# Adding b_v in a decoder layer's v projection: a TensorE matmul of three bf16 parts in place of VectorE's addition

## The chip, the cores and the metric

One Trainium2 chip. The kernel runs on 8 cores, each with one of the 8 sequences of the batch and all weights; the cores don't talk to each other. The metric is the device time in microseconds of the slowest core, and of several runs the median.

## What is computed

A decoder layer with two parallel token mixers over x of 2048 x 1024 per core. The change lies in the second mixer, the spatial gating unit. Of the reference, what matters:

```python
h = jnp.einsum('bsd,dn->bsn', x, w_in[l]) + b_in[l]
c_q, c_kv, k_pe, z_a, u, v, z_b, g_a, g_b = split_columns(h)
...
def spatial_gating(u, v, ln_g, ln_b, w_s, b_s):
    u = jax.nn.gelu(u)
    v = layer_norm(jax.nn.gelu(v), ln_g, ln_b)
    # in chunks of 128 tokens: mixed = tril(w_s) @ v + b_s
    return u * mixed
...
y_b = spatial_gating(u, v, ...) * jax.nn.silu(z_b)
```

v has 512 columns, and b_v is its part of b_in: one number per column of v. Around it stand latent attention (8 heads), two sigmoid gates, an output projection and a layer norm.

## The kernel before

The kernel is written engine by engine (`sync`, `pool`, `tensor`, `scalar`, `vector`), each a fixed list of instructions; semaphores named after the writing engine (`p_` TensorE, `a_` ScalarE, `v_` VectorE, `g_` GpSimd, `d_` DMA) order them. An engine takes its list strictly in turn, so a wait holds everything behind it on that engine.

Stages in order: latents and rotary tables; queries, keys and values of the attention for four blocks of 512 tokens (`tc`); **the v stage**, on which the change lies; the gates z_b and u of the gating unit and its mixing (`mixed`), for four column groups `p` and four blocks `tc`; z_a; attention; the merge; the output rows.

The v stage has 16 tiles `t` of 128 tokens by 512 columns. It is laid out with tokens in the partitions, so that the layer norm's sums run along a row; b_v varies along the row too, and can't be a per-partition bias of ScalarE as the biases of the other projections are. A tile goes through these steps:

- TensorE, L793: eight matmuls into one of six PSUM banks (`VT`); from tile 4 on it waits until the addition of tile t - 6 has read the bank (`v_v1`).
- VectorE, L1241: adds `bvb`, b_v copied to all 128 partitions by a DMA, and writes the sum to one of four SBUF buffers `vt`. It waits for the matmuls (`p_v`) and until the scaled write of tile t - 4 has read that buffer (`a_nv`).
- ScalarE, L1033: gelu in place.
- VectorE, L1249, L1253, one tile behind: mean and variance. GpSimd, L574, L576: the inverse root. VectorE, L1260, two tiles behind: minus mean times scale.
- ScalarE, L1038, three tiles behind: the scaled write to `vn`, in bf16.

At step 2 of its loop VectorE also makes eight row sums (L1231). Behind the last tiles in ScalarE's list come the first z_b outputs (`zb_out`, L1026); TensorE goes on without a pause to z_b of blocks 0 to 2, u of blocks 0 to 2, z_b of block 3 and u of block 3 (`project`, L651), each group eight matmuls. z_b of block 3 takes the bank of block 0 and waits for its output (L1026); u of block 3 waits in the same way for L1053. z_b needs ScalarE's silu table and u its gelu table, so `table` (L1019) loads one between them.

On GpSimd the query rotations (`query_rope`, L533 and L535, four pairs) and casts of weights (L506) come before and within the v stage. SP sends each rotated pair on (`scatter_q`, L435), and behind the last of them the gate weights (`load`, L420); b_v is loaded at L445.

Of the kernel before, what the change touches and what calls it, by code (L numbers as in the profile page):

```python
# [8 lines left out]
BF16 = mybir.dt.bfloat16  # L9
I32 = mybir.dt.int32  # L10
AF = mybir.ActivationFunctionType
ALU = mybir.AluOpType
# [139 lines left out]
def build():  # L152
# [20 lines left out]
    out = nc.dram_tensor("out", [S_, D_], F32, kind="ExternalOutput").ap()  # L173

    with ExitStack() as st:
# [4 lines left out]
        def sem(name):  # L180
            return st.enter_context(nc.semaphore(name))


        xTb = sb("xTb", [128, 8, S_], BF16)
# [22 lines left out]
        ps = st.enter_context(nc.psum_tensor("ps", [128, 8, 512], F32))  # L207
# [31 lines left out]
        Rw = ZA[:, 4096:6144].rearrange("p (j n) -> p j n", j=4)  # L239
        SQ = ZA[:, 6144:8192].rearrange("p (j n) -> p j n", j=4)  # L240
        rp = ang + [SQ[:, 2, :]]
        bvb = SQ[:, 1, :]
        vn = ZA[:, 0:4096].bitcast(BF16).rearrange("k (t f) -> k t f", t=16)
        vt = [ZA[:, 4096 + i * 512:4608 + i * 512] for i in range(4)]
        za = ZA[:, :].rearrange("p (c n) -> p c n", c=4)
# [33 lines left out]
        def ring(i):  # L279
            k = i % NRING  # L280
            return wbf[:, k * 1024:(k + 1) * 1024].rearrange("p (c n) -> p c n", c=8)


        d_pos, d_col, d_cst, d_bv, d_one, d_kpe, d_rot, d_ln = (sem(n) for n in (
            "d_pos", "d_col", "d_cst", "d_bv", "d_one", "d_kpe", "d_rot", "d_ln"))
        d_st = [sem("d_st%d" % i) for i in range(NEARLY)]
# [17 lines left out]
            "a_exp", "a_ln", "a_rd", "a_m", "a_sq", "a_c"))  # L304
        v_rope, v_rw, v_zero, v_one, v_cn, v_kpe, v_k, v_vv, v_qn, v_qx, v_b2 = (sem(n) for n in (
            "v_rope", "v_rw", "v_zero", "v_one", "v_cn", "v_kpe", "v_k", "v_vv", "v_qn", "v_qx", "v_b2"))
        v_v1, v_st, v_ag, v_mix, v_yb, v_max, v_nm, v_nt, v_o, v_m, v_r, v_mean, v_g, v_b = (sem(n) for n in (
            "v_v1", "v_st", "v_ag", "v_mix", "v_yb", "v_max", "v_nm", "v_nt", "v_o", "v_m", "v_r", "v_mean", "v_g", "v_b"))


        pieces = []
# [184 lines left out]
        def pool(e):  # L496
# [62 lines left out]
            for i in range(NE + 2, NE + 4):  # L559
                cast(i)  # L560
            query_rope(2)
            query_rope(3)


# [80 lines left out]
        def tensor(e):  # L645
# [135 lines left out]
            for t in range(16):  # L781
                b = VT[t % 6]
                if t < 2:
                    w.wait_ge(a_k, 12 + t + 1)
                    w.wait_ge(v_k, 12 + t + 1)
                elif t == 2:
                    w.wait_ge(a_vv, 8)
                elif t == 3:
                    w.wait_ge(v_vv, 8)
                else:  # L790
                    w.wait_ge(v_v1, t - 5)
                for dk in range(8):
                    i = e.matmul(ps[:, b, :], lhsT=xTb[:, dk, t * 128:(t + 1) * 128], rhs=wV[:, dk, :],  # L793
                                 start=dk == 0, stop=dk == 7)
                i.then_inc(p_v, 1)
                if t == 2:
                    w.wait_ge(a_k, 16)
                    w.wait_ge(v_k, 16)
                    w.wait_ge(g_const, 8)
                    for b in range(2):  # L800
                        e.matmul(ps[:, b, :], lhsT=onesb[:, :], rhs=wsb[:, b * 512:(b + 1) * 512], start=True,
                                 stop=True).then_inc(p_b2, 1)


            def mixed(p, tc):
                w.wait_ge(a_nv, 16)
                w.wait_ge(v_v1, 16)
                w.wait_ge(v_mix, 4 * p + tc - 1)
                for k in range(4):
                    for half in range(2):  # L810
                        g = 2 * p + half
                        i = e.matmul(ps[64 * half:64 * half + 64, 6 + tc % 2, k * 128:(k + 1) * 128],
                                     lhsT=vn[:, 4 * tc + k, g * 64:(g + 1) * 64], rhs=wsb[:, g * 128:(g + 1) * 128],
                                     start=True, stop=True)
                i.then_inc(p_mix, 1)

            w.wait_ge(v_b2, 8)
            for p in range(4):
                w.wait_ge(g_cast, g_in[2 * p])
                w.wait_ge(g_cast, g_in[2 * p + 1])  # L820

                for what, tc in (("zb", 0), ("zb", 1), ("zb", 2), ("u", 0), ("u", 1), ("u", 2), ("zb", 3), ("u", 3)) if p == 0 else (
                        ("zb", 0), ("zb", 1), ("zb", 2), ("zb", 3), ("u", 0), ("u", 1), ("u", 2), ("u", 3)):
                    n = 4 * p + tc
                    if what == "zb":
                        if p:
                            mixed(p - 1, tc)
                        if n == 2:
                            w.wait_ge(v_v1, V_DONE[2])
                        w.wait_ge(a_zb, n - 2)  # L830
                        project(ring(2 * p), tc, ps[:, n % 3, :]).then_inc(p_zb, 1)
                    else:
                        if n < 3:
                            w.wait_ge(v_v1, V_DONE[3 + n])
                        w.wait_ge(a_u, n - 2)
                        project(ring(2 * p + 1), tc, ps[:, 3 + n % 3, :]).then_inc(p_u, 1)
            for tc in range(NT):
# [103 lines left out]
        def scalar(e):  # L941
# [87 lines left out]
            for s_ in range(19):  # L1029
                if s_ < 16:  # L1030
                    t = s_
                    w.wait_ge(v_v1, t + 1)
                    e.activation(out=vt[t % 4], in_=vt[t % 4], func=AF.Gelu_apprx_tanh).then_inc(a_v, 1)  # L1033
                if s_ >= 3:
                    t = s_ - 3
                    st6, mv, rs, nmr = vstat[t % 4]
                    w.wait_ge(v_nv, t + 1)
                    e.activation(out=vn[:, t, :], in_=vt[t % 4], func=AF.Identity, bias=nmr, scale=rs).then_inc(a_nv, 1)  # L1038
                if s_ >= 16:
                    zb_out(s_ - 16)  # L1040
# [68 lines left out]
        def vector(e):  # L1109
# [122 lines left out]
                                           scalar=sg_b[rows, p:p + 1], in1=bias2[rows, p, :], op0=ALU.mult,  # L1232
                                           op1=ALU.add).then_inc(v_b2, 1)

            w.wait_ge(d_bv, 16)
            for s_ in range(19):
                if s_ < 16:
                    t = s_
                    w.wait_ge(p_v, t + 1)
                    w.wait_ge(a_nv, t - 3)  # L1240
                    e.tensor_tensor(out=vt[t % 4], in0=ps[:, VT[t % 6], :], in1=bvb, op=ALU.add).then_inc(v_v1, 1)  # L1241
                if s_ == 2:
                    row_sums()
                if 1 <= s_ < 17:
                    t = s_ - 1
                    st6, mv, rs, nmr = vstat[t % 4]
                    w.wait_ge(a_v, t + 1)
                    w.wait_ge(v_ag, t - 3)
                    e.bn_stats(out=st6, in_=vt[t % 4]).then_inc(v_st, 1)  # L1249
                    w.wait_ge(v_st, t + 1)  # L1250
                    w.wait_ge(v_nv, t - 3)
                    w.wait_ge(g_rs, 2 * (t - 3))
                    e.bn_aggr(out=mv, in_=st6).then_inc(v_ag, 1)  # L1253
                if 2 <= s_ < 18:
                    t = s_ - 2
                    st6, mv, rs, nmr = vstat[t % 4]
                    w.wait_ge(v_ag, t + 1)
                    w.wait_ge(g_rs, 2 * t + 2)
                    w.wait_ge(a_nv, t - 3)
                    e.scalar_tensor_tensor(out=nmr, in0=mv[:, 0:1], scalar=-1.0, in1=rs, op0=ALU.mult,  # L1260
                                           op1=ALU.mult).then_inc(v_nv, 1)
# [202 lines left out]
```

## Time and profile before

| | us |
|---|---|
| median of 3 runs | 721.67 |
| lowest and highest run | 718.62, 722.24 |
| profiled execution, its own time | 721.56 |
| its span, slowest core (core 5) | 720.0 |
| spans of the 8 cores | 714.4 to 720.0 |
| busy on core 5: TensorE, VectorE, ScalarE, GpSimd | 650.3, 409.8, 398.3, 258.3 |

The span runs from the first to the last instruction on a core; the execution's own time is 1.6 us longer. Busy times are sums over all stages, and a stage's limit is to be read from its own rows: which wait ends last there. TensorE's matmuls are pipelined: one of 512 columns is shown with 0.38 us while the next starts 0.22 us after it.

### The profile page before, as it was taken

How to read it: one execution, taken by the hardware profiler on the slowest of the kernel's cores; microseconds unless marked ns; L12 is line 12 of the kernel's file. 1: busy time of each engine (PE TensorE's matmuls, PEld its weight loads, DVE VectorE, ACT ScalarE, POOL GpSimd, SP SyncE). 2: the span in 40 equal slices, each digit the busy share in tenths (PEclk: the TensorE clock that was granted, in tenths of full speed). 3: DMA queues.
4: the chain of work that ended last, by engine and by line, in shares of the span. 5: the costliest groups of instructions: out<-in, count | busy, mean ns of one | idle time of the engine just before them, and what ended most of it. 6: DMA issues, size and time to landing. Idle time of an engine off the chain costs nothing.

```text
span 720.0 us, 11444 instructions; the slowest of 8 cores (714.4 to 720.0 us)
## 1 busy us (share of the span) xinstructions
PE 650.3 (90%) x3210; PEld 287.4 (40%) x3210; DVE 409.8 (57%) x658; ACT 398.3 (55%) x684; POOL 258.3 (36%) x260
## 2 busy tenths in 40 slices
PE   3798979969989988999999999889999999999993
PEld 0233333424434544444444343324444444444441
DVE  4656768733344578888888888702222222224776
ACT  0456774574542378887778888873222222223664
POOL 3754233525540124121111111002544344353986
PEclk9999999989998999999999999989999999999998
DMA  8983134301312000010000000000653334510634
GB/s 256 280 258 88 29 98 110 118 1 59 89 60 59 30 1 1 2 61 1 2 1 1 2 1 1 2 1 0 205 173 126 138 121 146 175 60 30 234 147 176
DMA packets 26637, 60.15 MB, mean 84 GB/s; under 512 B 3152, under 2 KB 14928, under 8 KB 26448
## 3 DMA queue, kind: packets, MB, share of 16 engines
q1 hardware_dynamic: 26144, 58.96, 25.5%
q8 instruction: 29, 0.48, 0.3%
q10 hardware_dynamic: 432, 0.45, 0.2%
q14 instruction: 32, 0.26, 0.1%
HBM read 48.85 MB, written 8.39 MB: 79 GB/s over the span
## 4 chain that ended last, share of the span: by engine, by line
PE 74%; ACT 8%; issue 7%; DVE 6%; DMA 3%; POOL 1%; DVEq 0%; SPq 0%; ACTq 0%; POOLq 0%
PE ps L651 28%; PE ps L885 9%; PE ps L936 8%; PE ps L850 7%; PE ps L898 7%; PE ps L924 4%; PE ps L920 4%; ACT tmp L1075 3%; DMA wst<-w_lat 2%; PE ps L666 2%; ACT ZA L1038 2%; DVE ZA L1241 1%; DMA wst<-w_v 1%; PE ps L888 1%; PE ps L853 1%
## 5 line engine op out<-in xcount | busy, mean ns | idle before, releaser
L651 PE MATMUL ps<-xTb,wbf 128*128 128x512 bf16 x896 | 208.9, 386 | 11.4 <-ACT tmp L1026 3.6
L1075 ACT ACTIVATE tmp<-ps 128x512 bf16<-128x512 f32 (+1 forms) x320 | 159.8, 531 | 42.0 <-PE ps L885 19.9
L651 PEld LDWEIGHTS ps<-xTb,wbf 128*128 128x128 bf16 x896 | 86.9, 99 | 116.6 <-issue 18.5
L885 PE MATMUL ps<-qT,kT 97*128 97x512 bf16 (+1 forms) x320 | 111.7, 354 | 16.8 <-ACT tmp L1075 12.7
L1291 DVE TENSOR_REDUCE mx<-ps 128x2 f32<-128x1024 f32 x96 | 113.6, 1215 | 4.6 <-PE ps L850 2.6
L898 PE MATMUL ps<-tmp,Vp 128*128 128x512 bf16 (+1 forms) x320 | 105.1, 353 | 0.2
L1315 DVE SCALAR_TENSOR_TENSOR Vp<-Vp,ps 128x512 f32<-128x512 f32 x32 | 22.0, 687 | 126.6 <-PE ps L924 126.6
L850 PE MATMUL ps<-kT,qT 96*128 96x512 bf16 (+2 forms) x320 | 89.8, 349 | 2.4 <-DVE mx L1291 2.2
L601 POOL TENSOR_TENSOR tmp<-tmp,ZA 128x512 f32<-128x512 f32 x16 | 20.2, 1266 | 192.6 <-ACT tmp L1084 192.6
L1295 DVE TENSOR_REDUCE mx<-ps 128x1 f32<-128x128 f32 (+3 forms) x128 | 56.7, 484 | 35.8 <-PE ps L853 35.2
L1092 ACT ACTIVATE Vp<-ps,bmh 128x512 f32<-128x512 f32 x32 | 22.0, 687 | 86.0 <-PE ps L651 86.0
L613 POOL TENSOR_TENSOR kT<-Vp 128x512 bf16<-128x512 f32 x32 | 40.6, 1267 | 80.5 <-DVE Vp L1317 80.5
L885 PEld LDWEIGHTS ps<-qT,kT 97*128 97x128 bf16 x320 | 30.9, 97 | 95.0 <-issue 84.1
L936 PE MATMUL ps<-qT,kT 128*128 128x512 bf16 x256 | 55.4, 379 | 0.0
L506 POOL CAST wbf<-wst 128x1024 bf16<-128x1024 f32 x36 | 37.5, 1050 | 39.5 <-PE ps L651 35.1
L1095 ACT ACTIVATE Vp<-ps,bmh 128x512 f32<-128x512 f32 x32 | 22.0, 687 | 33.3 <-PE ps L651 33.3
L850 PEld LDWEIGHTS ps<-kT,qT 96*128 96x128 bf16 x320 | 29.5, 98 | 24.0 <-issue 7.5
L898 PEld LDWEIGHTS ps<-tmp,Vp 128*128 128x128 bf16 x320 | 30.9, 99 | 17.4 <-issue 1.6
L936 PEld LDWEIGHTS ps<-qT,kT 128*128 128x128 bf16 x256 | 25.0, 98 | 30.2
L642 POOL TENSOR_TENSOR xTb<-xTb,Vp 128x1024 f32<-128x1024 f32 x15 | 35.4, 2362 | 0.0
L1309 DVE COPY tmp<-ps 64x512 f32<-64x512 f32 x32 | 21.9, 684 | 20.4 <-PE ps L898 19.9
L924 PE MATMUL ps<-YB,wbf 128*128 128x512 bf16 x128 | 32.9, 379 | 0.0
(142 smaller groups left out, 854.9 us busy)
## 6 DMA issues: line engine op xcount, KB each, us to landing
wst<-w_g SPq DMA_DIRECT2D x36, 512.0 KB, 4.4
out<-xTb SPq DMA_DIRECT2D x15, 512.0 KB, 2.7
wst<-w_o SPq DMA_DIRECT2D x8, 512.0 KB, 6.2
qT<-x SPq DMA_DIRECT2D x8, 512.0 KB, 5.5
wst<-xTc SPq DMA_DIRECT2D x7, 512.0 KB, 8.3
qT<-xTc SPq DMA_DIRECT2D x6, 512.0 KB, 10.4
wst<-w_v SPq DMA_DIRECT2D x4, 512.0 KB, 7.0
qT<-nmT SPq DMA_DIRECT2D x128, 0.2 KB
```

The costliest lines, as they stand in the source:

```text
L506: e.tensor_copy(out=dst, in_=s_).then_inc(g_cast, 1)
L613: e.tensor_tensor(out=mg[:, m, ts(tc)], in0=TA[it % 3], in1=TB[it % 3], op=ALU.add).then_inc(g_add, 1)
L642: e.tensor_tensor(out=rr[(t - 1) % NR], in0=rr[(t - 1) % NR], in1=lnB, op=ALU.add).then_inc(g_o, 1)
L651: i = e.matmul(dst, lhsT=lhsT[:, dk, :], rhs=xTb[:, dk, ts(tc)], start=dk == 0, stop=dk == 7)
L850: j = e.matmul(ps[:, b + k, 0:wide], lhsT=qT[0:96, h, t * 128:(t + 1) * 128], rhs=kT[0:96, h, seg * 512:seg * 512 + wide], start=True, sto ...
L885: i = e.matmul(ps[:, slot % 2, c0:512], lhsT=kT[0:97, h, j * 128:(j + 1) * 128], rhs=qT[0:97, h, c * 512 + c0:(c + 1) * 512], start=True, ...
L898: e.matmul(ps[:, 2 + u % 2, c0:512], lhsT=V4[:, j, v0:v0 + 128], rhs=PT[slot % NP][:, c0:512], start=j == 0, stop=j == 4 * c + 3).then_inc ...
L924: i = e.matmul(ps[:, b + 3, :], lhsT=wab[:, 4 + p, :], rhs=ybT[:, p, ts(tc)], start=p == 0, stop=p == 3)
L936: i = e.matmul(ps[:, b + half, :], lhsT=mg[:, kc, t * 128:(t + 1) * 128], rhs=wOut[:, kc, half * 512:(half + 1) * 512], start=kc == 0, sto ...
L1075: e.activation(out=PT[slot % NP][:, c0:512], in_=ps[:, slot % 2, c0:512], func=AF.Exp, scale=QSCALE).then_inc(a_exp, 1)
L1291: e.tensor_reduce(out=mx[u % 2][:, 2 * i:2 * i + 2, seg], in_=ps[:, b:b + 2, :], axis=X, op=ALU.max).then_inc(v_max, 1)
L1295: e.tensor_reduce(out=mx[u % 2][:, 2 * i + k, seg:seg + 1], in_=ps[:, b + k, 0:128 * (2 * i + k + 1)], axis=X, op=ALU.max).then_inc(v_max, 1)
```

## The change

b_v is written as a sum of three bf16 numbers, each taking what the one before it leaves. GpSimd makes them from `bvb` in six new instructions between its third and its fourth query rotation: in `brows`, partitions 64 to 95 hold the first part, 32 to 63 the second, 0 to 31 the third, and `ones32` holds 1/32 everywhere. A ninth matmul per tile, of 96 rows, adds the 32 copies of each part times 1/32 to the tile in PSUM. VectorE's addition is gone; ScalarE's gelu reads PSUM and writes `vt`, so it now waits for the matmuls and for its own scaled write of tile t - 4, and the bank is free for TensorE after the gelu (`a_v` in place of `v_v1`).

```diff
-        bvb = SQ[:, 1, :]
+        bvb, brest = SQ[:, 1, :], SQ[:, 0, :]
+        brows, ones32 = SQ[:, 3, 0:256].bitcast(BF16), SQ[:, 3, 256:320].bitcast(BF16)
...
             query_rope(2)
+
+            w.wait_ge(v_cn, 16)
+            w.wait_ge(d_bv, 16)
+            e.memset(ones32, 1.0 / 32).then_inc(g_bv, 1)
+            e.tensor_copy(out=brows[:, :], in_=bvb).then_inc(g_bv, 1)
+            w.wait_ge(g_bv, 2)
+            e.tensor_tensor(out=brest[0:64, :], in0=bvb[0:64, :], in1=brows[0:64, :], op=ALU.subtract).then_inc(g_bv, 1)
+            w.wait_ge(g_bv, 3)
+            e.tensor_copy(out=brows[0:64, :], in_=brest[0:64, :]).then_inc(g_bv, 1)
+            w.wait_ge(g_bv, 4)
+            e.tensor_tensor(out=brest[0:32, :], in0=brest[0:32, :], in1=brows[0:32, :], op=ALU.subtract).then_inc(g_bv, 1)
+            w.wait_ge(g_bv, 5)
+            e.tensor_copy(out=brows[0:32, :], in_=brest[0:32, :]).then_inc(g_bv, 1)
             query_rope(3)
...
-                    w.wait_ge(v_v1, t - 5)
+                    w.wait_ge(a_v, t - 5)
                 for dk in range(8):
-                    i = e.matmul(ps[:, b, :], lhsT=xTb[:, dk, t * 128:(t + 1) * 128], rhs=wV[:, dk, :],
-                                 start=dk == 0, stop=dk == 7)
-                i.then_inc(p_v, 1)
+                    e.matmul(ps[:, b, :], lhsT=xTb[:, dk, t * 128:(t + 1) * 128], rhs=wV[:, dk, :],
+                             start=dk == 0, stop=False)
+                w.wait_ge(g_bv, 6)
+                e.matmul(ps[:, b, :], lhsT=ones32[0:96, :], rhs=brows[0:96, :], start=False, stop=True).then_inc(p_v, 1)
...
-                    w.wait_ge(v_v1, t + 1)
-                    e.activation(out=vt[t % 4], in_=vt[t % 4], func=AF.Gelu_apprx_tanh).then_inc(a_v, 1)
+                    w.wait_ge(p_v, t + 1)
+                    w.wait_ge(a_nv, t - 3)
+                    e.activation(out=vt[t % 4], in_=ps[:, VT[t % 6], :], func=AF.Gelu_apprx_tanh).then_inc(a_v, 1)
...
-            w.wait_ge(d_bv, 16)
             for s_ in range(19):
-                if s_ < 16:
-                    t = s_
-                    w.wait_ge(p_v, t + 1)
-                    w.wait_ge(a_nv, t - 3)
-                    e.tensor_tensor(out=vt[t % 4], in0=ps[:, VT[t % 6], :], in1=bvb, op=ALU.add).then_inc(v_v1, 1)
```

Three more waits of TensorE, in `mixed` and ahead of z_b and u, change from `v_v1` to `a_v` in the same way.

On GpSimd, ahead of the v stage, the rows before are these (L533 and L535 are the pairs of a query rotation, the CAST is of a v weight, L574 and L576 belong to tile 0 of the stage):

```order
L506 CAST YB<-wst 128x1024 x2
L533 TENSOR_TENSOR wbf<-tmp 128x512
L535 TENSOR_TENSOR wbf<-tmp,ZA 128x512
L533 TENSOR_TENSOR wbf<-tmp 128x512
L535 TENSOR_TENSOR wbf<-tmp,ZA 128x512
L574 TENSOR_SCALAR small<-small 128x1
L576 TENSOR_TENSOR small<-small,nhalf 128x1
```

and after:

```order
L508 CAST YB<-wst 128x1024 x2
L535 TENSOR_TENSOR wbf<-tmp 128x512
L537 TENSOR_TENSOR wbf<-tmp,ZA 128x512
L567 MEMSET ZA 128x128
L568 CAST ZA<-ZA 128x512
L570 TENSOR_TENSOR ZA<-ZA 64x512
L572 CAST ZA<-ZA 64x512
L574 TENSOR_TENSOR ZA<-ZA 32x512
L576 CAST ZA<-ZA 32x512
L535 TENSOR_TENSOR wbf<-tmp 128x512
L537 TENSOR_TENSOR wbf<-tmp,ZA 128x512
```

The six new instructions stand between the third and the fourth rotation.

On TensorE, from the last values of the attention (L759) to the gate matmuls (L651), the rows before:

```order
L759 MATMUL ps<-YB,tmp 128x512 x4
L793 MATMUL ps<-YB,xTb 128x512 x24
L801 MATMUL ps<-wsb,onesb 128x512 x2
L793 MATMUL ps<-YB,xTb 128x512 x104
L651 MATMUL ps<-xTb,wbf 128x512 x64
```

and the first of them after, the pair of eight and one going on to tile 15:

```order
L774 MATMUL ps<-YB,tmp 128x512 x4
L808 MATMUL ps<-YB,xTb 128x512 x8
L811 MATMUL ps<-ZA 128x512
L808 MATMUL ps<-YB,xTb 128x512 x8
L811 MATMUL ps<-ZA 128x512
L808 MATMUL ps<-YB,xTb 128x512 x8
L811 MATMUL ps<-ZA 128x512
L817 MATMUL ps<-wsb,onesb 128x512 x2
```

Each tile has one matmul more, with both operands in ZA, where `ones32` and `brows` lie; nothing else moved.

## Rows read from the trace of the kernel before

**Rows 1.** The page's first line.

```profile
span 720.0 us, 11444 instructions; the slowest of 8 cores (714.4 to 720.0 us)
```

**Rows 2.** Chain of waits in order of time: start us, us, what. V stage.

```profile
124.44 0.81 ACT ZA L1038
...
148.89 0.81 ACT ZA L1038
```

**Rows 3.** Timeline, one tile: start us, us, engine, line, operation [idle before <-releaser].

```profile
131.11 0.80 ACT L1038 ACTIVATE ZA<-ZA,small 128x512 bf16<-128x512 f32 x1
...
132.01 0.69 DVE L1241 TENSOR_TENSOR ZA<-ps,ZA 128x512 f32<-128x512 f32 x1 [0.43 <-ACT ZA L1038]
...
132.80 0.63 ACT L1033 ACTIVATE ZA<-ZA 128x512 f32<-128x512 f32 x1 [0.89 <-DVE ZA L1241]
133.33 0.80 ACT L1038 ACTIVATE ZA<-ZA,small 128x512 bf16<-128x512 f32 x1
```

**Rows 4.** Timeline, TensorE's matmuls from the v stage to the gates.

```profile
111.92 6.03 PE L793 MATMUL ps<-YB,xTb 128*128 128x512 bf16 x24
...
118.21 22.61 PE L793 MATMUL ps<-YB,xTb 128*128 128x512 bf16 x104
140.66 10.52 PE L651 MATMUL ps<-xTb,wbf 128*128 128x512 bf16 x48
154.76 3.31 PE L651 MATMUL ps<-xTb,wbf 128*128 128x512 bf16 x8 [3.58 <-ACT tmp L1026]
161.46 3.37 PE L651 MATMUL ps<-xTb,wbf 128*128 128x512 bf16 x8 [3.39 <-ACT tmp L1053]
...
165.10 1.90 PE L651 MATMUL ps<-xTb,wbf 128*128 128x512 bf16 x8
```

**Rows 5.** Windows: us, busy by engine, granted clock (PEclk), DMA share, GB/s.

```profile
148.00:150.00 2.00, 2.00 (x11) 0.94 (x10) 1.40 (x5) 1.33 (x2) 0.56 (x3) 1.00 0.00 0
...
162.00:164.00 2.00, 2.00 (x7) 0.61 (x5) 0.00 (x0) 0.47 (x1) 2.00 (x3) 0.50 0.03 8
```

**Rows 6.** Timeline, TensorE in the attention, weights of 97 and 128 rows.

```profile
303.17 0.38 PE L885 MATMUL ps<-qT,kT 97*128 97x512 bf16 x1
303.40 0.38 PE L898 MATMUL ps<-tmp,Vp 128*128 128x512 bf16 x1
...
303.37 0.10 PEld L898 LDWEIGHTS ps<-tmp,Vp 128*128 128x128 bf16 x1
```

**Rows 7.** Timeline, ScalarE between z_b and u.

```profile
158.87 1.28 ACT L1019 ACT_TABLE_LOAD   x1
...
161.78 0.69 ACT L1053 ACTIVATE ZA<-ps,col 128x512 f32<-128x512 f32 x1
```

**Rows 8.** Timeline, GpSimd and SP ahead of and in the v stage.

```profile
93.41 0.33 SPq L445 DMA_DIRECT2D ZA<-b_v  x1
...
105.29 1.26 POOL L535 TENSOR_TENSOR wbf<-tmp,ZA 128x512 bf16<-128x512 f32 x1
...
110.29 1.26 POOL L533 TENSOR_TENSOR wbf<-tmp 128x512 bf16<-128x512 f32 x1 [3.74 <-DMA qT<-wbf]
...
113.49 13.70 SPq L420 DMA_DIRECT2D wst<-w_g  x4
...
119.43 1.04 POOL L506 CAST wbf<-wst 128x1024 bf16<-128x1024 f32 x1
```

**Rows 9.** GpSimd's groups by form: line, operation, count | busy us, mean ns.

```profile
L515 POOL CAST YB<-kT 128x512 bf16<-128x512 f32 x1 | 0.8, 799 | 0.0
...
L522 POOL MEMSET onesb<- 128x128 bf16 x1 | 0.2, 205 | 0.4 <-POOLq L153 0.4
```

**Rows 10.** Timeline, TensorE on core 1: z_b, u, and the next z_b.

```profile
151.58 3.57 PE L651 MATMUL ps<-xTb,wbf 128*128 128x512 bf16 x8 [4.44 <-ACT tmp L1026]
158.54 3.57 PE L651 MATMUL ps<-xTb,wbf 128*128 128x512 bf16 x8 [3.39 <-ACT tmp L1053]
...
162.61 2.76 PE L651 MATMUL ps<-xTb,wbf 128*128 128x512 bf16 x8
```

More of the change, by code:

```diff
@@ L281, in ring @@
             return wbf[:, k * 1024:(k + 1) * 1024].rearrange("p (c n) -> p c n", c=8)
+        g_bv = sem("g_bv")
         d_pos, d_col, d_cst, d_bv, d_one, d_kpe, d_rot, d_ln = (sem(n) for n in (
@@ L306, in build @@
             "v_rope", "v_rw", "v_zero", "v_one", "v_cn", "v_kpe", "v_k", "v_vv", "v_qn", "v_qx", "v_b2"))
-        v_v1, v_st, v_ag, v_mix, v_yb, v_max, v_nm, v_nt, v_o, v_m, v_r, v_mean, v_g, v_b = (sem(n) for n in (
-            "v_v1", "v_st", "v_ag", "v_mix", "v_yb", "v_max", "v_nm", "v_nt", "v_o", "v_m", "v_r", "v_mean", "v_g", "v_b"))
+        v_st, v_ag, v_mix, v_yb, v_max, v_nm, v_nt, v_o, v_m, v_r, v_mean, v_g, v_b = (sem(n) for n in (
+            "v_st", "v_ag", "v_mix", "v_yb", "v_max", "v_nm", "v_nt", "v_o", "v_m", "v_r", "v_mean", "v_g", "v_b"))
         pieces = []
@@ L806, in mixed @@
                 w.wait_ge(a_nv, 16)
-                w.wait_ge(v_v1, 16)
+                w.wait_ge(a_v, 16)
                 w.wait_ge(v_mix, 4 * p + tc - 1)
@@ L828, in tensor @@
                         if n == 2:
-                            w.wait_ge(v_v1, V_DONE[2])
+                            w.wait_ge(a_v, V_DONE[2])
                         w.wait_ge(a_zb, n - 2)
@@ L833, in tensor @@
                         if n < 3:
-                            w.wait_ge(v_v1, V_DONE[3 + n])
+                            w.wait_ge(a_v, V_DONE[3 + n])
                         w.wait_ge(a_u, n - 2)
```

## The prediction

> **What bounds the kernel now.** I read the chain of waits first, in order of time, and looked for lines of the edited loop in it. Most of the span of 720.0 us [rows 1] lies on TensorE there, but between 124 and 149 us the chain runs through ScalarE: the scaled write of tile t (L1038) stands in it 12 times, from 124.44 to 148.89 us [rows 2], so 24.45 / 11 = 2.22 us from tile to tile. The timeline shows why [rows 3]: ScalarE's L1038 frees a `vt` buffer (0.80 us), VectorE's addition L1241 begins 0.10 us later and takes 0.69, ScalarE's gelu L1033 begins 0.10 us after that, and 0.53 us later the next L1038 starts. 0.80 + 0.10 + 0.69 + 0.10 + 0.53 = 2.22. The loop crosses between two engines twice a tile, and the addition the change removes lies in the loop.
>
> TensorE is not in this loop. It goes through the v matmuls without a break, 104 of them in 22.61 us or 0.217 us each, then through 48 gate matmuls, and only at 151.18 us does it stop, for 3.58 us, on ScalarE's gate output (L1026), which stands in ScalarE's queue behind the last tiles [rows 4]. After that stall eight matmuls (z_b, sequence block 3) take 3.31 us; eight of the same kind take 1.90 at 165.10 [rows 4]. The granted clock is 1.00 in 148:150 and 0.50 in 162:164 [rows 5], the upper and the lower of the two levels (2.4 and 1.2 GHz). Then comes a second stall of 3.39 us, on L1053, and eight matmuls of u, block 3, in 3.37 us [rows 4].
>
> So what the stage costs the kernel is read on TensorE from 111.92 to 161.46 us, not from the 2.22 us loop itself: two stalls and two slow groups, and only the first stall comes from the tail of the loop.
>
> **The change part by part.** *Added to TensorE, on the path.* 16 matmuls of 512 columns with 96 rows. Price 0.217 each [rows 4]; a matmul with a 97-row weight is followed by the next one after 0.23 us, one of 128 rows after 0.22 [rows 6], so fewer rows cost neither more nor less. 16 x 0.217 = 3.48 us. A bound from the other side: nothing below 0.217 is to be had for 512 columns; above, the whole 0.38 us of an unpipelined one and its 0.10 us weight load [rows 6] (third rival).
>
> *Removed from VectorE and the loop.* 16 additions of 0.69 us [rows 3]. What is late next? ScalarE alone needs 0.80 + 0.10 (its own signal) + 0.69 for a gelu that reads PSUM (nearest row: gelu of u from PSUM, L1053, 0.69 [rows 7]; 0.63 from SBUF) = 1.59 us a tile at most, 1.33 if they overlap as the 0.53 of rows 3 does. VectorE keeps the statistics; they and the addition fit into 2.22 us now, so without its 0.69 they need 1.53 at most. TensorE's nine matmuls need 9 x 0.217 = 1.96 us. So TensorE becomes the slowest of the stage and the others follow it. ScalarE then finishes its last gelu just behind TensorE's last tile, near 144.5 us, and the first gate output near 148.5 (gelu, two scaled writes, a table load of 1.28 [rows 7], the gate).
>
> *What this does to the first stall.* TensorE's 48 gate matmuls now end at 151.18 + 3.48 = 154.66 us. The gate output is there some 6 us earlier, so the stall of 3.58 is gone, and the next group follows in the pipeline, 0.16 us before its predecessor's end (0.38 taken, 0.22 apart): it starts at 154.50 instead of 154.76. That is only 0.26 us: **the added matmuls use up the stall they remove.** What is gained on top is the clock: without the stall the group runs in 1.90 us and not in 3.31, 1.41 us less.
>
> *The second stall stays.* It is a chain within itself: z_b of block 3 ends, ScalarE puts it out, loads the gelu table (158.87, 1.28 us [rows 7]) and puts out u of block 0, and only then may TensorE write the bank of u, block 3 [rows 4]. All of it shifts by the same amount. I take the u group at the 3.37 us it has now.
>
> *GpSimd's preparation, six new instructions between its second-last and last query rotation.* That place is idle now: the rotation ends at 105.29 + 1.26 = 106.55 us and the last one waits for a DMA until 110.29 [rows 8]. Prices: the memset 0.21, a cast of 512 columns 0.80 [rows 9], a subtraction as the rotation's 1.26 [rows 8], five hand-overs of 0.10 [rows 3]: 0.21 + 3 x 0.80 + 2 x 1.26 + 0.50 = 5.63 us, so ready at 112.2. Lower bound, the casts at half of the 1.04 us for 1024 columns [rows 8]: 4.8, ready at 111.4. Upper bound, all six at 1.27 and hand-overs of 0.20: 8.6, ready at 115.2. The load of b_v is issued at 93.41 [rows 8], 13 us ahead, so I price its wait at nothing. TensorE asks for the rows first at the ninth matmul of tile 0: of its 24 matmuls from 111.92 to 117.95 the last 16 are 0.216 apart, so the ninth place is at 114.33. Slack 2.1 us; at the upper bound a stall of 0.9 us.
>
> *What is queued behind it on GpSimd and SP.* The last query rotation moves from 110.29 to 112.3, and with it SP's last scatter and the weight loads behind it, from 113.49 to about 115.5; the first cast of a gate weight moves from 119.43 to 121.4 at most [rows 8]. TensorE needs that weight at 144 us. GpSimd's next scale factor has to wait for VectorE's row sums anyway. Priced at nothing; the cover is the 6 us that ScalarE is ahead at the first gate output.
>
> *Sum.* -3.58 - 0.16 - 1.41 + 3.48 = -1.67 us. The profiled execution took 721.56 us with a span of 720.0 [rows 1] and stands 0.1 below the median of 721.67. 721.56 - 1.67 = **719.9 us**. Everything behind 161 us is set relative to TensorE (casts wait for its groups, loads for the casts), so I let the shift through whole.
>
> **The rivals.** *One: the clock comes back altogether.* With one stall in place of two the u group might run at the upper level: 3.37 - 1.90 = 1.47 less, 718.4. Against it: a stall of 3.39 remains, and where another core had a similar stall it ran at the lower level behind it [rows 5, 10]. 12%.
>
> *Two: the lower level lasts longer.* On core 5 the second slow group was 3.37 us and the next was back at speed; on core 1 that group took 3.57 and the next still 2.76 [rows 10], together 0.20 + 0.86 = 1.06 us more, which puts the sum at 721.0. Which of the two a core gets isn't decided by anything that the change touches. 18%. The same rows give the opposite case: core 1's first stall was 4.44 us, so a core like that gains 0.86 more from losing it, and if both slow groups go as well, over 5 us. As the slowest core: 5%, near 717.
>
> *Three: the ninth matmul breaks the stream, slower than before.* Its weights are another tile's, loaded between groups of eight. If the load didn't hide and the matmul didn't overlap, it would cost 0.38 + 0.10 = 0.48 us, 16 x 0.48 = 7.7 in place of 3.48: 724.1. The change loses from 0.217 + 1.67 / 16 = 0.32 us per added matmul on. Against it: the v matmuls each load other weights and still come 0.217 apart, and where 97-row and 128-row weights alternate, a load runs at 303.37 inside the matmul of 303.17 [rows 6]. 5%. The Trainium skill (TensorE: Matmul & The Clock Gate, section The mechanism) says that a weight load overlaps a running matmul only if the two use different row groups; rows 0 to 95 and 0 to 127 share three of four, so by it each added matmul would show its load, 16 x 0.10 = 1.6 us, and the time would be 721.5. The rows of this trace go against that rule.
>
> *Four: ScalarE doesn't get ahead* (its wait on its own last write, or PSUM, costs what the addition did). Then the first gate output comes at the old time, TensorE arrives at 154.5 and waits 0.3 us, at the upper clock: -1.41, or 720.2. That is the forecast again, so this half of the change hardly matters to the time.
>
> **How the numbers follow.** The forecast, with rival four in it, has 60%; one 12%, two 18%, the large gain 5%, three 5%. The shown runs lie from 718.62 to 722.24, so a median may be off by about 1 us. The range goes from 717.5 (718.4 less 0.9) to 722.2 (721.2 plus 1.0), which takes in the 0.9 us of a late GpSimd and leaves out the ends of three and of the large gain. About 0.5%, 3.6 us, is what a measurement can tell from no change. Faster by more needs the large gain or rival one with a lucky median, 9%; slower by more needs rival three and then some, 3%; the rest, 88%, is within.
>
> **What the profile after would show.** The v matmuls near 0.217 us each, nine a tile, with no wait on GpSimd at the first ninth; ScalarE's scaled writes about 1.96 us apart; no stall of TensorE before z_b, block 3, and that group in 1.9 us; one stall of 3.4 us before u, block 3, with the clock at 0.50 behind it. The forecast is wrong if the added matmuls are over 0.25 us each, if GpSimd's rows come after 114.3, or if the u group runs in 1.9 us.

## The result, and the profile after

The changed kernel takes 717.73 us (median; 714.58 the lowest) against 721.07 for the kernel before, run beside it: ratio 0.9948, 95% interval 0.9931 to 0.9966. A second set of runs gave 717.93 against 722.52, ratio 0.994 (0.9917 to 0.9963). So the change gains about 0.5%, some 4 us, where the prediction had 1.67. Runs in which the cores of one half of the chip ran longer at a lower clock are left out of all ratios and means.

Since the slowest core isn't the same one in every execution, a second number is used below: the **mean core span**, the mean of the spans of all 8 cores over the runs of a kernel. It is 717.6 to 718.0 for the kernel before in every comparison, and 713.1 and 713.6 for the changed one.

The first lines of the page after, where core 0 is the slowest:

```profile
span 715.0 us, 11468 instructions; the slowest of 8 cores (710.2 to 715.0 us)
...
PE 647.3 (91%) x3226; PEld 287.1 (40%) x3226; DVE 403.5 (56%) x642; ACT 397.3 (56%) x684; POOL 261.8 (37%) x266
```

The cores lie from 710.2 to 715.0 us, where they lay from 714.4 to 720.0 [rows 1]: it is not one core that gained. TensorE's timeline on core 0, from the first ninth matmul to the mixing (start us, us, engine, line, operation, idle before and what ended it), answers to [rows 4]:

```profile
114.23 0.38 PE L811 MATMUL ps<-ZA 96*128 96x512 bf16 x1
...
142.14 1.89 PE L808 MATMUL ps<-YB,xTb 128*128 128x512 bf16 x8
143.86 0.38 PE L811 MATMUL ps<-ZA 96*128 96x512 bf16 x1
144.08 12.25 PE L666 MATMUL ps<-xTb,wbf 128*128 128x512 bf16 x56
159.72 2.65 PE L666 MATMUL ps<-xTb,wbf 128*128 128x512 bf16 x8 [3.39 <-ACT tmp L1070]
...
162.87 2.49 PE L666 MATMUL ps<-xTb,wbf 128*128 128x512 bf16 x8
```

The ninth matmul at 143.86 is followed 0.22 us later by the next. z_b of blocks 0 to 2, u of blocks 0 to 2 and z_b of block 3 are now one piece, 56 matmuls in 12.25 us: the stall of 3.58 us is gone, and z_b of block 3 is no longer slow. The second stall, 3.39 us, stands as it was. The u group behind it took 2.65 us here. Core by core it differs; these are the same group on core 5 and on core 6:

```profile
158.32 1.89 PE L666 MATMUL ps<-xTb,wbf 128*128 128x512 bf16 x8 [3.40 <-ACT tmp L1070]
...
156.07 3.57 PE L666 MATMUL ps<-xTb,wbf 128*128 128x512 bf16 x8 [3.39 <-ACT tmp L1070]
```

The same stall, and once the group runs at the upper of the two levels of the clock (core 5, granted clock 1.00 from 156 to 160 us), once at the lower (core 6, 0.50). Before the change it was 3.37 us or more on the cores shown [rows 4, 10].

ScalarE on core 0, in the same columns, answers to [rows 3]:

```profile
139.05 0.80 ACT L1055 ACTIVATE ZA<-ZA,small 128x512 bf16<-128x512 f32 x1
140.50 0.60 ACT L1050 ACTIVATE ZA<-ps 128x512 f32<-128x512 f32 x1 [0.65 <-PE ps L811]
141.00 0.80 ACT L1055 ACTIVATE ZA<-ZA,small 128x512 bf16<-128x512 f32 x1
...
144.40 0.60 ACT L1050 ACTIVATE ZA<-ps 128x512 f32<-128x512 f32 x1 [0.65 <-PE ps L811]
...
147.71 0.69 ACT L1042 ACTIVATE tmp<-ps,col 128x512 f32<-128x512 f32 x1
```

From scaled write to scaled write it is now 141.00 - 139.05 = 1.95 us instead of 2.22, and in the later tiles, as in the two shown here, ScalarE waits 0.65 us for TensorE's ninth matmul: TensorE sets the pace. The gelu from PSUM takes 0.60 us. The first gate output comes at 147.71, 3.5 us after the end of TensorE's last tile (143.86 + 0.38).

GpSimd on core 0, from the first and the last of its six new instructions on, answers to [rows 8]:

```profile
106.66 0.21 POOL L567 MEMSET ZA<- 128x128 bf16 x1
...
110.88 0.60 POOL L576 CAST ZA<-ZA 32x512 bf16<-32x512 f32 x1
111.45 1.25 POOL L535 TENSOR_TENSOR wbf<-tmp 128x512 bf16<-128x512 f32 x1
...
118.72 1.04 POOL L508 CAST wbf<-wst 128x1024 bf16<-128x1024 f32 x1
```

The parts of b_v are ready at 111.48, 2.75 us before the first ninth matmul asks for them, and no wait shows there.

### The profile page after: what moved, and what is told of

It is laid out like the page before. It is cut to its first block, busy times and chain, and to the rows that moved or that the text cites. A ratio compares the mean times of both kernels' runs of the same rounds, so it can differ in the third digit from the quotient of the medians.

```text
span 715.0 us, 11468 instructions; the slowest of 8 cores (710.2 to 715.0 us)
## 1 busy us (share of the span) xinstructions
PE 647.3 (91%) x3226; PEld 287.1 (40%) x3226; DVE 403.5 (56%) x642; ACT 397.3 (56%) x684; POOL 261.8 (37%) x266
## 4 chain that ended last, share of the span: by engine, by line
PE 77%; ACT 6%; issue 6%; DMA 5%; DVE 5%; POOL 1%; DVEq 0%; SPq 0%; ACTq 0%; POOLq 0%
PE ps L666 29%; PE ps L901 9%; PE ps L952 8%; PE ps L866 7%; PE ps L914 6%; PE ps L808 4%; PE ps L940 4%; PE ps L936 4%; DMA wst<-xTc 4%; ACT tmp L1092 3%; PE ps L681 2%; DMA wst<-w_v 1%; PE ps L904 1%; ACT tmp L1098 1%; PE ps L869 1%
## 5 line engine op out<-in xcount | busy, mean ns | idle before, releaser
L666 PE MATMUL ps<-xTb,wbf 128*128 128x512 bf16 x896 | 206.4, 383 | 7.8 <-ACT tmp L1070 3.4
L901 PE MATMUL ps<-qT,kT 97*128 97x512 bf16 (+1 forms) x320 | 109.0, 345 | 18.6 <-ACT tmp L1092 14.5
L914 PE MATMUL ps<-tmp,Vp 128*128 128x512 bf16 (+1 forms) x320 | 102.7, 346 | 0.2
L936 PE MATMUL ps<-ZA,wbf 128*128 128x512 bf16 x128 | 32.8, 379 | 0.0
```

The lines of the kernel that those rows point to most:

```text
L666: i = e.matmul(dst, lhsT=lhsT[:, dk, :], rhs=xTb[:, dk, ts(tc)], start=dk == 0, stop=dk == 7)
L901: i = e.matmul(ps[:, slot % 2, c0:512], lhsT=kT[0:97, h, j * 128:(j + 1) * 128], rhs=qT[0:97, h, c * 512 + c0:(c + 1) * 512], start=True, ...
L914: e.matmul(ps[:, 2 + u % 2, c0:512], lhsT=V4[:, j, v0:v0 + 128], rhs=PT[slot % NP][:, c0:512], start=j == 0, stop=j == 4 * c + 3).then_inc ...
L936: e.matmul(ps[:, b + 2, :], lhsT=wab[:, p, :], rhs=ya(p, tc), start=p == 0, stop=p == 3)
```

## Where the time went, stage by stage

From the start of TensorE's first matmul of each stage to that of the next, mean of the 8 cores of a profiled execution (before, after and "new order": of two), in us. The kernels of the other columns are told of below.

| stage | before | after | matmul alone | before + idle matmuls | after, new order |
|---|---|---|---|---|---|
| v matmuls | 28.38 | 32.09 | 32.14 | 28.21 | 32.17 |
| z_b and u up to u, block 3 | 21.19 | 15.64 | 16.66 | 20.23 | 12.09 |
| u, block 3 | 3.35 | 2.44 | 2.95 | 1.82 | 1.82 |
| mixing, other groups | 53.11 | 53.46 | 53.20 | 52.70 | 52.74 |
| start of the scores | 37.77 | 37.46 | 37.86 | 37.70 | 38.11 |
| attention | 230.51 | 229.73 | 229.99 | 229.27 | 230.25 |
| sum | 374.31 | 370.82 | 372.80 | 369.93 | 367.18 |

The last two stages, the merge and the output rows, take 232.4 us in all five. After minus before: +3.71 in the v matmuls, 16 more of them; -5.55 up to u, block 3, of which 4.04 are the first stall and 1.50 z_b of block 3; -0.91 for the u group; +0.35; -0.31; -0.78; together -3.49. The first stall and the longer v stage nearly cancel (-0.33). What is gained beyond that, 3.2 us, lies in stages where TensorE does the same work in less time: z_b of block 3 and the u group at once, and the attention 100 to 300 us later.

## The experiments

Two questions: what each half of the change is worth (the matmul in place of the addition; ScalarE freed from VectorE's hand-over), and whether the gain is the shorter loop or TensorE's clock.

**The kernel before, again**, unchanged, sets the noise.

> The kernel before, unchanged, to see on all cores where its granted clock falls and how long its stages take a second time. If the low clock late in the attention (about 254 us and 464 us from the span's start, on five and six of eight cores in the first profile) belongs to the kernel, it is there again on most cores and the mean span is near 716.5 us. If it was chance, it shows on other cores or not at all and the mean span is 1 to 2 us shorter. The time itself within 0.3% of before either way.

Measured: 722.0 us, ratio 1.0002 (0.9988 to 1.0016), mean core span 717.7. Differences of under 0.15% can't be told from none.

**The matmul alone.** The ninth matmul runs, but its weights are zero; VectorE's addition and the gelu from SBUF are back, and TensorE waits for the addition (`v_v1`) again.

```diff
-            e.memset(ones32, 1.0 / 32).then_inc(g_bv, 1)
+            e.memset(ones32, 0.0).then_inc(g_bv, 1)
...
-                    w.wait_ge(p_v, t + 1)
-                    w.wait_ge(a_nv, t - 3)
-                    e.activation(out=vt[t % 4], in_=ps[:, VT[t % 6], :], func=AF.Gelu_apprx_tanh).then_inc(a_v, 1)
+                    w.wait_ge(v_v1, t + 1)
+                    e.activation(out=vt[t % 4], in_=vt[t % 4], func=AF.Gelu_apprx_tanh).then_inc(a_v, 1)
...
+                    w.wait_ge(p_v, t + 1)
+                    w.wait_ge(a_nv, t - 3)
+                    e.tensor_tensor(out=vt[t % 4], in0=ps[:, VT[t % 6], :], in1=bvb, op=ALU.add).then_inc(v_v1, 1)
```

> The ninth matmul and GpSimd's six instructions stay (the matmul adds zero), but VectorE's addition of b_v and the gelu from SBUF are put back: the change without its shortening of the loop. Theory one (TensorE's own line sets the time, the added matmuls only fill the first stall): the scaled writes are 2.2 us apart as before, the v matmuls end about 3.5 us later, the first stall of 3.6 to 4.4 us shrinks to 0 to 1 us, and z_b of block 3 runs at the upper clock; time 1.0 to 2.5 us below before, 719 us. Theory two (the loop over VectorE and ScalarE is what the change gains by): the 16 matmuls are a plain loss, 3.5 us above before, 724.5 us.

Measured: 720.98 us, ratio 0.9973 (0.9957 to 0.9989), mean core span 715.9, that is 1.65 less than before and 2.5 more than after. TensorE on core 2, from z_b to u of block 3:

```profile
146.34 10.52 PE L666 MATMUL ps<-xTb,wbf 128*128 128x512 bf16 x47
157.30 1.67 PE L666 MATMUL ps<-xTb,wbf 128*128 128x512 bf16 x7 [0.45 <-ACT tmp L1042]
162.90 3.23 PE L666 MATMUL ps<-xTb,wbf 128*128 128x512 bf16 x8 [3.92 <-ACT tmp L1069]
```

The added matmuls alone move TensorE so far back that only 0.45 us of the first stall is left here, up to 0.97 on another core, and z_b of block 3 runs at the upper level. This is 16 matmuls of pure extra work that make the kernel faster. But what this kernel lacks of the change is worth more still: the rest of the first stall, a second stall that is longer by 0.32 us, and a slower u group. (The record of one matmul is missing ahead of the second stall, as the x7 shows, so the 3.92 is too long; cores with all their records have 3.71, against 3.39 after the change.) In the table this column is longer than the column after by 1.02 us up to u, block 3, by 0.51 in it, and by 0.66 from the start of the scores to the end of the attention (and 0.26 shorter in the mixing).

**Without the ninth matmul.** b_v is left out altogether; the gelu reads PSUM as in the changed kernel.

```diff
-                    e.matmul(ps[:, b, :], lhsT=xTb[:, dk, t * 128:(t + 1) * 128], rhs=wV[:, dk, :],
-                             start=dk == 0, stop=False)
-                w.wait_ge(g_bv, 6)
-                e.matmul(ps[:, b, :], lhsT=ones32[0:96, :], rhs=brows[0:96, :], start=False, stop=True).then_inc(p_v, 1)
+                    i = e.matmul(ps[:, b, :], lhsT=xTb[:, dk, t * 128:(t + 1) * 128], rhs=wV[:, dk, :],
+                                 start=dk == 0, stop=dk == 7)
+                i.then_inc(p_v, 1)
```

> The changed kernel without its ninth matmul; b_v is left out of the sum, all else is as changed. Theory one: TensorE is the slowest of the stage, so its 16 matmuls at 0.217 us are all on the path and the time falls by 3.5 us against the changed kernel, to 714.2 us; ScalarE's scaled writes are 1.73 us apart and there is still no stall ahead of z_b of block 3. Theory two (ScalarE's chain over mean, variance and the inverse root sets the pace once the addition is gone): the writes stay over 1.9 us apart, a stall comes back ahead of z_b of block 3, and less than 1.5 us is gained.

Measured: 713.85 us, ratio 0.9883 (0.9857 to 0.9909), mean core span 710.2, 2.9 to 3.4 less than after. Sixteen matmuls at 0.217 are 3.48: the ninth matmuls cost their own time and nothing besides.

**Another order of the groups**: z_b of blocks 0 to 3, then u of blocks 0 to 3, so that the bank of u, block 3, is asked for later.

```diff
-                for what, tc in (("zb", 0), ("zb", 1), ("zb", 2), ("u", 0), ("u", 1), ("u", 2), ("zb", 3), ("u", 3)) if p == 0 else (
+                for what, tc in (
                         ("zb", 0), ("zb", 1), ("zb", 2), ("zb", 3), ("u", 0), ("u", 1), ("u", 2), ("u", 3)):
```

> The changed kernel with TensorE's order of the first gate groups as in the other three: z_b of blocks 0 to 3, then u of blocks 0 to 3, instead of z_b 0 to 2, u 0 to 2, z_b 3, u 3. Theory one (the second stall of 3.4 us is a chain within itself that the order makes, now that ScalarE is ahead): z_b 3 is asked for at 149.3 us, 0.9 us after the first gate output (148.4), u 3 at 156 us, 1.8 us after its chain; no stall is left there, the clock doesn't fall there, and the time is 4 us below the changed kernel, 713.7 us. Theory two (the stall moves to z_b 3, since ScalarE's first gate output comes later on some cores): 1 to 2 us of stall remain on the slowest core and the gain is 2 us or less.

Measured: 715.08 us, ratio 0.9907 (0.988 to 0.9934), mean core span 710.2, 2.9 to 3.4 less than after. Run once more on another chip:

> e4 unchanged, for more runs and beside e11 on one chip: mean span over cores 710.2 us as in its first runs, 7.4 us below before.

714.96 us, ratio 0.9899 (0.9879 to 0.9919), mean core span 710.0. TensorE on core 1:

```profile
148.90 13.98 PE L666 MATMUL ps<-xTb,wbf 128*128 128x512 bf16 x64
162.81 0.41 PE L828 MATMUL ps<-wsb,ZA 128*64 128x128 bf16 x8
```

All 64 matmuls of the first z_b and u groups follow one another without a stall. Between v and the scores this kernel is 4.8 us shorter than after (last column of the table: 3.55 + 0.62 + 0.72, less 0.08); from there to the end of the attention it gives 1.2 back (0.65 + 0.52).

**The same order in the kernel before**, the same edit:

> The kernel before with the order of the first gate groups that e4 has (z_b of blocks 0 to 3, then u), the change undone. Theory one (the order is only good once ScalarE is ahead): TensorE asks for z_b of block 3 at 146 us and waits until the first gate output at 154.7, a stall of 8 to 9 us in place of 3.6 and 3.4; then u 0 to 2 and u 3 without another stall; u 3 begins near 162 us as before, and the time is within 2 us of before, 722 us. Theory two (one stall is always better than two, the clock falls once): 3 us or more below before, 719 us.

Measured: 723.15 us, ratio 1.0002 (0.9991 to 1.0012). TensorE on core 3:

```profile
142.50 5.34 PE L651 MATMUL ps<-xTb,wbf 128*128 128x512 bf16 x24
156.59 10.66 PE L651 MATMUL ps<-xTb,wbf 128*128 128x512 bf16 x40 [8.74 <-ACT tmp L1026]
```

Two stalls become one of 8.74 us, since ScalarE comes to its first gate output only behind its loop. So the order is worth 3 us with the change and nothing without it: ScalarE's lead is what makes it possible.

**The changed kernel, again**, beside the next runs on their chip.

> The changed kernel again, for the mean span of all cores in many runs and a second profile of its granted clock. If what it gained beyond the first stall (the u group behind the second stall, and no low clock late in the attention) belongs to the change, the mean span is 713 us at a mean clock of 0.984, as in its first 12 runs, and at 254 and 464 us the clock is at 1.00 on nearly all cores. If that was chance, the mean clock lies between 0.976 and 0.980 and the mean span near 715 us.

717.93 us, ratio 0.994 (0.9917 to 0.9963), mean core span 713.6.

**Idle matmuls behind the u group.** Four, then 13 matmuls whose result nothing reads are put between u of block 3 and the mixing.

```diff
                     if what == "zb":
+                        if n == 4:
+                            w.wait_ge(a_v, 16)
+                            for _ in range(4):
+                                e.matmul(ps[:, 7, :], lhsT=xTb[:, 0, 0:128], rhs=xTb[:, 0, 0:512], start=True, stop=True)
```

> The changed kernel with 4 more matmuls of 512 columns on TensorE between u of block 3 and the second column group; nothing reads their output. Theory one (whatever happens before 161 us goes through to the end as its own length): 4 x 0.217 = 0.9 us more in the mean span over cores, 714.0 us, and nothing else changes. Theory two (where TensorE's idle moments fall against the steps of its clock decides whether the clock falls again at 254 and 464 us): the shift is small, and I expect the same 0.9 us, with no fall at 464 us.

> The same with 13 more matmuls, 2.8 us. Theory one: 2.8 us more than the changed kernel in the mean span over cores, 715.9 us, and the granted clock at 464 us stays at 1.00. Theory two: by where the clock fell in the profiles of before and of e1, this shift puts the idle moment near 462 us where it was there, so most cores fall to 0.50 near 464 us again, the stretch from the first scores to the merge takes about 1 us more, and the mean span is 716.9 us or more.

Measured: 721.17 us, ratio 0.9978 (0.9965 to 0.9991), and 721.71, ratio 0.9983 (0.9971 to 0.9995); mean core spans 715.2 and 717.0, 1.5 and 3.3 more than the changed kernel beside them. From the u group to the end of the mixing they cost 0.74 and 2.74 us, near 4 x 0.217 = 0.87 and 13 x 0.217 = 2.82; of the rest, 0.89 and 0.39 us show from the start of the scores to the end of the attention. A fall of the clock near 464 us, which theory two has for 13 of them, showed on no core: a shift of that length doesn't bring it back. The mean span is the 717 us that theory two forecast, but without its cause. What did fall more often is the clock at the start of the scores, on 5 and 3 cores instead of 2.

**Idle matmuls in the kernel before**, 16 where it waits before z_b of block 3 and 15 before u of block 3. The addition, the loop and both waits stay.

```diff
                     if what == "zb":
+                        if n == 3:
+                            w.wait_ge(v_v1, 15)
+                            for _ in range(16):
+                                e.matmul(ps[:, 7, :], lhsT=xTb[:, 0, 0:128], rhs=xTb[:, 0, 0:512], start=True, stop=True)
...
+                        if n == 3:
+                            for _ in range(15):
+                                e.matmul(ps[:, 7, :], lhsT=xTb[:, 0, 0:128], rhs=xTb[:, 0, 0:512], start=True, stop=True)
```

> The kernel before, the change undone, with matmuls that nothing reads in its two stalls: 16 ahead of z_b of block 3 (3.5 us) and 15 ahead of u of block 3 (3.3 us). VectorE's addition and the 2.22 us loop stay as they were. Theory one (beyond the stall, what the change gains is clock: TensorE is no longer idle twice for over 3 us): both stalls shrink to below 1 us but the groups begin when they began before; z_b of block 3 takes 1.7 to 1.9 us, u of block 3 about 1.8, and less low clock follows late in the attention; the mean span over cores falls by 3 to 4 us, to 714 us, as much as by the whole change. Theory two (the gain needs the shorter loop): the mean span falls by less than 1 us.

Measured: 718.25 us, ratio 0.9951 (0.9931 to 0.9972), mean core span 713.6, 3.94 less than before: about as much as the whole change gives. TensorE on core 4:

```profile
150.34 3.62 PE L833 MATMUL ps<-xTb 128*128 128x512 bf16 x16
154.05 1.89 PE L651 MATMUL ps<-xTb,wbf 128*128 128x512 bf16 x8
155.78 3.40 PE L841 MATMUL ps<-xTb 128*128 128x512 bf16 x15
159.65 1.89 PE L651 MATMUL ps<-xTb,wbf 128*128 128x512 bf16 x8 [0.47 <-ACT tmp L1060]
...
161.81 1.90 PE L651 MATMUL ps<-xTb,wbf 128*128 128x512 bf16 x8
```

The stalls are as long as they were, only filled, and both groups now take 1.89 us. In the table the column agrees: nothing is gained in the v matmuls, 0.96 up to u, block 3, 1.53 in it, 0.41 in the mixing and 1.24 in the attention. The work, its order and the length of the stalls are those of the kernel before, so this shows that TensorE's clock alone is worth 4 us here.

**Idle matmuls in the changed kernel**, 15 before u of block 3.

```diff
+                        if n == 3:
+                            w.wait_ge(a_v, 16)
+                            for _ in range(15):
+                                e.matmul(ps[:, 7, :], lhsT=xTb[:, 0, 0:128], rhs=xTb[:, 0, 0:512], start=True, stop=True)
```

> The changed kernel with 15 matmuls that nothing reads ahead of u of block 3, in the stall of 3.39 us that is left. Theory one (the low clock behind that stall comes from the idle time): u of block 3 begins when it began, takes 1.8 us in place of 2.4, and the mean span falls by 0.6 us, to 712.8 us. Theory two (the clock falls there whatever stands in the stall): 2.4 us as before, mean span within 0.3 us of the changed kernel, or above it.

Measured: 719.0 us, ratio 0.9953 (0.9932 to 0.9973), mean core span 713.7 against 713.1 and 713.6 for the changed kernel. TensorE on core 1:

```profile
158.01 3.40 PE L854 MATMUL ps<-xTb 128*128 128x512 bf16 x15
161.57 1.89 PE L666 MATMUL ps<-xTb,wbf 128*128 128x512 bf16 x8 [0.15 <-ACT tmp L1074]
```

The u group runs in 1.89 us, on all 8 cores: it is the idle time in the second stall that lets the clock fall there. Against the profile of the changed kernel again it is 0.64 us shorter in the mean of the cores and the stage behind it 0.76. But the start of the scores took 38.14 us instead of 37.56 and the attention 0.21 more. Of 1.40 us gained, 0.79 is given back there, and over all runs nothing of the gain is seen.

**Six tiles by VectorE.** With the new order, tiles 0 to 3, 6 and 10 are added by VectorE as before, without a ninth matmul, and ScalarE's gelu reads `vt` there; the other ten keep it.

```diff
+        ADDED = (0, 1, 2, 3, 6, 10)
...
-                w.wait_ge(g_bv, 6)
-                e.matmul(ps[:, b, :], lhsT=ones32[0:96, :], rhs=brows[0:96, :], start=False, stop=True).then_inc(p_v, 1)
+                if t not in ADDED:
+                    w.wait_ge(g_bv, 6)
+                    i = e.matmul(ps[:, b, :], lhsT=ones32[0:96, :], rhs=brows[0:96, :], start=False, stop=True)
+                i.then_inc(p_v, 1)
...
+                if s_ in ADDED:
...
+                    e.tensor_tensor(out=vt[t % 4], in0=ps[:, VT[t % 6], :], in1=bvb, op=ALU.add).then_inc(v_v1, 1)
```

> e4 (the changed kernel with z_b of blocks 0 to 3 ahead of u) with VectorE's addition put back on 6 of the 16 tiles (0 to 3, 6 and 10), where ScalarE has time, and no ninth matmul there. Theory one (TensorE sets the stage's time, 0.217 us per added matmul): 6 x 0.217 = 1.3 us less than e4 in the mean span over cores, with no stall ahead of z_b of block 3. Theory two (the round trip over VectorE holds ScalarE back and TensorE waits for a bank or for the first gate output): nothing gained, or a loss.

Measured: 713.14 us, ratio 0.9876 (0.9849 to 0.9903), mean core span 708.2, 1.8 less than the new order beside it. TensorE still has no stall behind the v matmuls (core 5):

```profile
143.50 13.98 PE L667 MATMUL ps<-xTb,wbf 128*128 128x512 bf16 x64
```

It is the fastest version, 1.2% faster than the kernel before: these six additions on VectorE cost nothing. How many more could go back before ScalarE comes too late to its first gate output wasn't measured.

## Why the prediction was wrong, point by point

The time, 717.73 us, lies at the lower end of the range, 2.2 us below the forecast; the gain is just above 0.5%, which the text gave 9%. The range's upper end is built on 721.2, where rival two's own sum is 721.0; the result doesn't hang on it.

**What held.** The price of a ninth matmul: 0.22 us to the next, and 2.9 to 3.4 us for all 16 by the run without them. The sentence of the Trainium skill (TensorE: Matmul & The Clock Gate, section The mechanism), by which their weight loads would show, isn't borne out by that run: with the loads exposed the 16 would have cost an estimated 16 x (0.217 + 0.10) = 5.1 us. TensorE as the slowest of the stage: 1.95 us a tile for a forecast of 1.96, ScalarE waiting 0.65 us in each of the later ones. The end of the loop: the last gelu starts just behind TensorE's last tile, and the first gate output 3.3 us behind that gelu (forecast 4.0). The first stall gone and z_b of block 3 without it at full speed: -1.50 in the mean for -1.41. The second stall unchanged at 3.39. GpSimd's parts: 4.8 us for 5.63, its casts 0.60 instead of 0.80, no wait. The moved weight casts: no cost, the first gate cast comes at 118.72.

**Failed: "I take the u group at the 3.37 us it has now."** It took 2.44 us in the mean of the cores instead of 3.35, behind a stall of the same 3.39 us: in the two profiles 1.89 us on 5 of 16 cores, 3.57 on 3, and between them on the rest. Rival one named the place and had it at 12% as all or nothing; it came on some cores. The argument against it was that another core, core 1, ran slowly behind such a stall [rows 10]. But these are its windows from 154 us on, in the columns of [rows 5]:

```profile
154.00:158.00 4.00, 1.15 (x3) 0.15 (x1) 0.00 (x0) 2.47 (x4) 0.00 (x0) 0.50 0.00 0
158.00:161.00 3.00, 2.46 (x6) 0.89 (x7) 0.00 (x0) 1.55 (x3) 2.46 (x3) 0.50 0.03 5
161.00:164.00 3.00, 3.00 (x15) 1.12 (x14) 0.75 (x1) 1.77 (x2) 3.00 (x3) 0.50 0.58 175
```

Its granted clock was still at 0.50 from the first stall, so it doesn't tell what the second does by itself. On core 5 it had come back, to 1.00 from 158 to 161 us, and fell again for the u group (0.51 from 161 to 164 us). Only eight matmuls lay between the two stalls, and now 56 lie ahead of the second in one piece, at 1.00. That the second stall slows the group where it is slow is shown by the run that fills it; that the 56 matmuls spare some cores is argued, not shown.

**Failed: "Everything behind 161 us is set relative to TensorE, so I let the shift through whole."** The order of the work is, but not its speed. In the attention the kernel before has a fall of the clock that the changed one hasn't. This is TensorE on core 5 of the kernel before, in columns as above; a matmul there costs 0.42 us instead of 0.21 from 468.57 on:

```profile
465.34 0.38 PE L898 MATMUL ps<-tmp,Vp 128*128 128x512 bf16 x1
466.95 0.38 PE L885 MATMUL ps<-qT,kT 97*128 97x512 bf16 x1 [1.23 <-ACT tmp L1075]
467.16 0.38 PE L898 MATMUL ps<-tmp,Vp 128*128 128x512 bf16 x1
...
468.57 0.63 PE L898 MATMUL ps<-tmp,Vp 128*128 128x512 bf16 x1
468.99 0.63 PE L885 MATMUL ps<-qT,kT 97*128 97x512 bf16 x1
469.42 0.63 PE L898 MATMUL ps<-tmp,Vp 128*128 128x512 bf16 x1
```

And the same place on core 5 of the changed kernel:

```profile
460.08 0.38 PE L914 MATMUL ps<-tmp,Vp 128*128 128x512 bf16 x1
461.69 0.38 PE L901 MATMUL ps<-qT,kT 97*128 97x512 bf16 x1 [1.23 <-ACT tmp L1092]
461.90 0.38 PE L914 MATMUL ps<-tmp,Vp 128*128 128x512 bf16 x1
...
463.17 0.38 PE L914 MATMUL ps<-tmp,Vp 128*128 128x512 bf16 x1
463.44 0.38 PE L901 MATMUL ps<-qT,kT 97*128 97x512 bf16 x1
463.66 0.38 PE L914 MATMUL ps<-tmp,Vp 128*128 128x512 bf16 x1
```

The idle time ahead is the same 1.23 us. The windows of 4 us behind it (us, busy by engine, granted clock, DMA share, GB/s), first before, then after:

```profile
468.00:472.00 4.00, 3.81 (x11) 1.15 (x10) 0.00 (x0) 2.87 (x6) 1.13 (x1) 0.57 0.00 0
```

```profile
464.00:468.00 4.00, 3.42 (x18) 1.16 (x18) 0.00 (x0) 3.50 (x8) 0.00 (x0) 1.00 0.01 4
```

From 262 to 480 us the mean granted clock was below 1.00 on 6 of 8 cores of the kernel before, on 6 of its second profile and on 7 with the new order in it; on none in either profile of the changed kernel, and on none when the kernel before had its idle matmuls. With the matmul alone it was 2 cores, with six tiles by VectorE 2, in all others none. So the falls there go with a long first stall that is left idle, though not with that alone; by what path a stall near 150 us acts on the clock near 465 us stays open. The difference in the attention is 0.8 to 1.2 us.

**Mis-sized: the first stall,** taken as core 5 has it, 3.58 us. It is 3.55 to 4.45 on the cores of that profile, 3.98 in the mean, and 3.78 in the mean of the second profile; from z_b of block 0 to z_b of block 3 the change took 4.04 away, for a forecast of 3.74.

**Failed: rival four's remark that ScalarE's lead "hardly matters to the time".** The price it gave for that case was right: 720.2, measured 720.98 beside a kernel before of 722.19 (-1.2, forecast -1.4), though partly by luck: 0.45 us or more of the first stall and 0.32 more of the second remain, and a faster u group and attention make up for them. But the lead is worth 2.3 to 2.8 us in the mean core span (715.9 against 713.6 and 713.1), by the rest of the stall, the u group and the later stages. The remark came from a sum in which a leftover stall of 0.3 us costs 0.3 us.

So the direction and the mechanism of the first stall were right, and two terms of the sum were set to zero that aren't: 0.9 us in the u group, 1.1 at the start of the scores and in the attention. With 0.30 for the stall and 0.09 for z_b of block 3, less 0.6 in the v matmuls and the mixing, that is the difference between -1.67 and the -3.49 of the table.

**Open.** What decides whether a core's clock falls at the start of the scores. Between 225 and 262 us it fell on 5 and 5 cores before, 0 and 2 after, 1 in the kernel before with idle matmuls, but on 6 and 5 with the new order in the changed kernel, which has no stall before the mixing, on 5 without the ninth matmul, and on 4 in the changed kernel with 15 idle matmuls. So fewer stalls don't give fewer falls there, and it is where the new order and those 15 matmuls lost part of what they had gained. One thing goes with it. Over all 14 profiles the mean granted clock of a core from 200 to 225 us, at the end of the mixing, was either 0.93 (38 cores) or 0.86 to 0.87 (74 cores). Of the 38 none fell between 225 and 262 us, of the 74 it was 56. And of the 56 cores that had stayed at 1.00 from 145 to 175 us, 47 had the lower value, of the other 56 only 27. So a core that is spared at u, block 3, more often pays later; this is a connection in the profiles and no cause that a run has shown.

## What to carry to other kernels

A stall of a matmul stream cost its length here and, on most cores, a group behind it at half the clock; price both, and do it over all cores, not over the slowest alone. Extra matmuls that fill a stall can be free or better, as 31 useless ones here gained about as much as a rewritten loop; but look at the later stages too, as what is gained locally may come back there. And an engine's lead is worth something even when its stall is gone: here it was the condition for an order of the groups without any stall, and for giving six of the additions back to VectorE.

## What the runs showed of the hardware

- The same stall of 3.39 us, after the same 56 matmuls, was followed by eight matmuls in 1.89 us on one core and in 3.57 on another of the same execution; the mean granted clock of a core was 0.976 over all runs before, 0.984 after.
- An edit at 115 to 160 us changed the clock's falls near 465 us: 6 of 8 cores before, none after, with 1.23 us of idle time ahead in both.
- Matmuls that nothing reads keep TensorE's clock up: 31 of them in two stalls took the kernel before from 722.18 to 718.25 us.
- A gelu of 128 x 512 took 0.60 us from PSUM without a bias, 0.63 from SBUF [rows 3] and 0.69 from PSUM with a bias [rows 7]. GpSimd's subtraction on 32 partitions took 1.14 us, on 64 1.15: fewer partitions made it no shorter.
